# A state-space scan with a signed table from ScalarE, outputs in two parts, and modulation three tiles behind

### What does this kernel compute?

```python
def s5_mixer(zl, zc, ...):
    for d in range(2):                        # forward, backward
        lam_dt, a_bar, b_bar = s5_discretize(a_re[d], a_im[d], log_dt[d], b_re, b_im)
        bul = orient(jnp.einsum('btgp,gnp->btgn', ul, b_bar))     # complex
        ...
        sl = s5_scan(bul.at[:, 0].add(a_bar * h0), a_bar)         # x[t] = a_bar * x[t-1] + bu[t]
        xl_dirs.append(orient(sl))
    ...
    y = jnp.real(jnp.einsum('gpn,btgn->btgp', c_mat, xl_dirs[0] + xl_dirs[1])) + d_mat * u
    y = jax.nn.gelu(y)
    return y * jax.nn.sigmoid(y @ glu_w + glu_b)

mod   = jax.nn.silu(c) @ w_mod[l] + b_mod[l]      # 1024 x 6144 matrix, of which 1024 x 4096 here
mod_c = jax.nn.silu(c_ctx) @ w_mod[l] + b_mod[l]
```

### What was edited?

- ScalarE keeps a signed copy of the imaginary table of each tile, (-ti, +ti), in four buffers. With it DVE multiplies the swapped halves and adds both halves in one operation of 320 columns, twice a tile, where it had an addition and a subtraction of 160.
- The inputs of the last four tiles (12 to 15) use banks 2 and 3. The outputs of the first eight groups need only tiles 0 to 3 and 8 to 11 and use banks 0 and 1; they are issued when the sixth of the eight pairs is scanned. The second half of the outputs is issued in two parts, the forward part before the last pair is done.
- The modulation pieces lag three tiles behind: nine are issued in the loop and seven between outputs, turns and glu. The w_mod loads, the spilled data and gw are put in another order on the queue; the reload of ca follows piece 5, not 10.
- ScalarE makes the copies of the first half (ys), DVE those of the second, each in halves of 64 chunks. The glu products and the final products are cut and ordered to match.

```diff
--- before.py
+++ after.py
@@ -899,7 +899,8 @@
     V.wv0 = A.view(V.w_back + 2176, 2, KT * P)
     V.Km = A.view(V.w_back + 2176 + 2048, S5G, P)
     V.yc = A.view(V.w_back + 2176, S5L, W_MIX)
-    V.ys = A.view(V.w_back, 2, T)
+    V.ys = [[A.view(V.ca_back, HALF), A.view(V.ca_back + 1152, HALF)],
+            [A.view(V.w_back + h * HALF, HALF) for h in range(2)]]
     return V
 
 
@@ -1865,14 +1866,16 @@
     rows = [A.view(H0 + 6 * T + i * HALF, HALF) for i in range(2)]
     pick = A.view(H0 + 7 * T, 2)
     gw = A.view(H0 + 7 * T + 16, 2, W_MIX)
-    sig = A.view(V.ca_back, 2, T)
+    sig = A.view(V.w_back + 2176, 2, T)
+    signed = [A.view(at, 2, NS) for at in (U5C0 + 1024, U5C0 + 1024 + 2 * NS, U5C0 + 1024 + 4 * NS, WR0 + 10368)]
     M_parts = S.first_half[:, 0]
     f32 = lambda v: v.bitcast(F32)
     w_mod = I["w_mod"].rearrange("l (k p) n -> p (l k) n", p=P)
     N_MOD = MOD_N - MOD_H
+    bank_of = [n % 4 for n in range(12)] + [2, 3, 2, 3]
     assert 2 * N_MOD == DT
     with memory(S) as ctx:
-        s = semaphores(nc, S, ctx, "s6", "back back2 gw dve v read out gelu turned2 ys table glu sig zeros m_hi m_lo")
+        s = semaphores(nc, S, ctx, "s6", "back back2 gw dve v read out gelu turned2 ys sign glu sig zeros m_hi m_lo")
         m = semaphores(nc, S, ctx, "mo", "w0 w1 w2 done rowc turned dve zero pick")
         pu = psum(nc, ctx, "s6_u", 2, PSB)
         pv = psum(nc, ctx, "s6_v", 4, PSB)
@@ -1887,16 +1890,15 @@
                     a = (MOD_H + n // 2) * HALF
                     sp.dma_start(ring[n % 3], w_mod[:, HK * (n % 2):HK * (n % 2) + HK, a:a + HALF])\
                         .then_inc(loaded[n % 3], 16)
-                for n in range(2):
-                    load(n)
+                load(0)
                 sp.dma_start(wv1, S.spill[:, V.N_CA:V.N_CA + 4 * T].rearrange("p (r n) -> p r n", r=2)[:, :, T:2 * T])\
                     .then_inc(s.back, 16)
-                load(2)
-                for n in range(3, DT):
+                for n in range(1, DT):
                     load(n)
-                    if n == 10:
+                    if n == 5:
                         sp.dma_start(A.view(V.ca_back, V.N_CA), S.spill[:, 0:V.N_CA]).then_inc(s.back2, 16)
-                sp.dma_start(gw, I["s5_glu_w"].rearrange("l (k p) n -> p (l k) n", p=P)).then_inc(s.gw, 16)
+                    if n == 8:
+                        sp.dma_start(gw, I["s5_glu_w"].rearrange("l (k p) n -> p (l k) n", p=P)).then_inc(s.gw, 16)
 
             @block.gpsimd
             def _(pool):
@@ -1927,44 +1929,35 @@
                         turn_row(q - 1)
 
                 def inputs(n):
-                    if n >= 4:
-                        pe.wait_ge(s.read, n - 3)
+                    before = [i for i in range(n) if bank_of[i] == bank_of[n]]
+                    if before:
+                        pe.wait_ge(s.read, before[-1] + 1)
                     if n == KT:
                         pe.wait_ge(s.back, 16)
                     d, t = n // KT, n % KT
                     for ri in range(2):
                         for e in range(2):
-                            mm = pe.matmul(pv[64 * e:64 * e + 64, n % 4, ri * NS:(ri + 1) * NS],
+                            mm = pe.matmul(pv[64 * e:64 * e + 64, bank_of[n], ri * NS:(ri + 1) * NS],
                                            wvT[d][:, ri, t, 64 * e:64 * e + 64],
                                            V.UT[:, 2 * t + e, S5CC * d:S5CC * d + NS], start=True, stop=True)
                     mm.then_inc(s.v, 1)
 
-                for n in range(4):
-                    inputs(n)
-                pe.wait_ge(m.pick, 3)
-                for n in range(DT - 2):
-                    if n + 4 < DT:
-                        inputs(n + 4)
-                    modulation(n)
-                pe.wait_ge(s.back2, 16)
-                pe.wait_ge(s.table, 1)
-
-                def outputs(half):
-                    for i in range(4):
-                        groups = [8 * half + 2 * i + e for e in range(2)]
-                        o = [pv[:, 2 * half + e, i * P:(i + 1) * P] for e in range(2)]
+                def outputs(half, i, d):
+                    groups = [8 * half + 2 * i + e for e in range(2)]
+                    o = [pv[:, 2 * half + e, i * P:(i + 1) * P] for e in range(2)]
+                    if d == 0:
                         for e in range(2):
-                            pe.matmul(o[e], V.UT[:, groups[e], S5CC:NS], K[:, groups[e], :], start=True, stop=False)
-                        for d in range(2):
-                            t = d * KT + groups[0] // 2
-                            first = S5P if d == 0 else 0
-                            c0 = S5CC - 1 if d == 0 else 1
-                            for ri in range(2):
-                                for e in range(2):
-                                    part = slice(64 * e, 64 * e + 64)
-                                    mm = pe.matmul(o[e], st[part, ri, t, c0:c0 + S5C], ca[ri][part, t, first:first + P],
-                                                   start=False, stop=(d == 1 and ri == 1))
-                    mm.then_inc(s.out, 1)
+                            pe.matmul(o[e], V.UT[:, groups[e], S5CC:NS], K[:, groups[e], :], start=(i == 0 or half == 0),
+                                      stop=False, skip_group_check=True)
+                    t = d * KT + groups[0] // 2
+                    first = S5P if d == 0 else 0
+                    c0 = S5CC - 1 if d == 0 else 1
+                    for ri in range(2):
+                        for e in range(2):
+                            part = slice(64 * e, 64 * e + 64)
+                            mm = pe.matmul(o[e], st[part, ri, t, c0:c0 + S5C], ca[ri][part, t, first:first + P],
+                                           start=False, stop=(d == 1 and ri == 1), skip_group_check=True)
+                    return mm
 
                 def turn_outputs(c):
                     pe.wait_ge(s.gelu, 2 * c + 2)
@@ -1974,21 +1967,58 @@
                                              S.ident)
                         t.then_inc(s.turned2, 1)
 
-                outputs(0)
-                modulation(DT - 2)
-                outputs(1)
-                modulation(DT - 1)
+                def glu(n, k):
+                    ch, h = n // 2, n % 2
+                    return pe.matmul(pv[:, n, :], gw[:, k, ch * P:(ch + 1) * P], V.ys[k][h], start=(k == 0),
+                                     stop=(k == 1), skip_group_check=True)
+
+                LAG = 3
+                for n in range(4):
+                    inputs(n)
+                pe.wait_ge(m.pick, 3)
+                for n in range(12):
+                    if n + 4 < 12:
+                        inputs(n + 4)
+                    if n >= 10:
+                        inputs(n + 2)
+                    if n >= LAG:
+                        modulation(n - LAG)
+                pe.wait_ge(s.back2, 16)
+                pe.wait_ge(s.dve, 8 * 6)
+                for i in range(4):
+                    for d in range(2):
+                        mm = outputs(0, i, d)
+                    if i == 1:
+                        inputs(14)
+                        inputs(15)
+                mm.then_inc(s.out, 1)
+                modulation(12 - LAG)
                 turn_outputs(0)
+                modulation(13 - LAG)
+                pe.wait_ge(s.read, DT)
+                for i in range(4):
+                    outputs(1, i, 0)
+                modulation(14 - LAG)
+                pe.wait_ge(s.dve, 8 * 8)
+                for i in range(4):
+                    mm = outputs(1, i, 1)
+                mm.then_inc(s.out, 1)
+                modulation(15 - LAG)
+                pe.wait_ge(s.gw, 16)
+                pe.wait_ge(s.sig, 4)
+                glu(0, 0)
+                glu(1, 0)
                 turn_outputs(1)
+                modulation(16 - LAG)
+                pe.wait_ge(s.ys, 2)
+                for n in range(2):
+                    glu(n, 1).then_inc(s.glu, 1)
+                for n in range(2, 4):
+                    glu(n, 0)
+                    glu(n, 1).then_inc(s.glu, 1)
+                for n in range(17 - LAG, DT):
+                    modulation(n)
                 turn_row(N_MOD - 1)
-                pe.wait_ge(s.gw, 16)
-                pe.wait_ge(s.ys, 4)
-                for n in range(4):
-                    ch, h = n // 2, n % 2
-                    for k in range(2):
-                        mm = pe.matmul(pv[:, n, :], gw[:, k, ch * P:(ch + 1) * P], V.ys[:, k, h * HALF:(h + 1) * HALF],
-                                       start=(k == 0), stop=(k == 1))
-                    mm.then_inc(s.glu, 1)
 
             @block.scalar
             def _(act):
@@ -2004,14 +2034,11 @@
                         part = slice(32 * j, 32 * j + 2)
                         nc.scalar.activation(rows[q % 2][part, :], pu[part, q % 2, :], ACT.Copy).then_inc(m.rowc, 1)
 
```

(84 more changed lines are left out.)

### Where does the old version spend its time?

The page is one execution under the profiler, slowest core; times in us unless marked ns, Lnnn a source line. Parts: engine busy times, 40 slices in busy tenths (PEclk is TensorE's granted clock), DMA queues, the critical chain, the costliest instruction groups (busy, mean ns, idle before and its releaser), DMA issues. The chain is left out here.

```text
span 2282.2 us, 27307 instructions
## 1 busy us (share of the span) xinstructions
PE 2177.7 (95%) x10681; PEld 1681.0 (74%) x10681; DVE 1378.8 (60%) x2070; ACT 879.1 (39%) x1480; POOL 333.2 (15%) x257
## 2 busy tenths in 40 slices
PE   6999998888999999999999889999999999999999
PEld 3878753567788888888888668996768977444887
DVE  4889759385887655555455685317856287567211
ACT  4454222452662233333434352326544333356110
POOL 1000000221334322220000100005200000364000
PEclk8999989879999999999999999999999999999999
DMA  7556039014524322236534231100131210113331
GB/s 274 161 179 204 19 74 336 24 38 157 148 92 125 97 84 83 84 106 226 190 124 129 66 92 48 38 1 19 65 88 56 56 38 19 74 39 107 83 89 50
DMA packets 232119, 227.29 MB, mean 100 GB/s; under 512 B 19154, under 2 KB 184330, under 8 KB 231064
## 3 DMA queue, kind: packets, MB, share of 16 engines
q1 hardware_dynamic: 204284, 200.76, 28.0%
q10 hardware_dynamic: 24364, 12.21, 1.9%
q0 software_dynamic: 3344, 12.58, 1.5%
HBM read 182.60 MB, written 41.74 MB: 98 GB/s over the span
## 5 line engine op out<-in xcount | busy, mean ns | idle before, releaser
L2550 PE MATMUL bk_in<-t_part,a 128*128 128x512 f32 x1272 | 294.7, 390 | 1.3 <-DVE arena L3025 0.9
L2550 PEld LDWEIGHTS bk_in<-t_part,a 128*128 128x128 f32 x1272 | 238.4, 188 | 53.0 <-issue 3.0
L2569 PE MATMUL bk_in<-hid_part,b_part 128*128 128x512 f32 x1056 | 242.0, 391 | 3.1 <-DVE b_part L2900 3.1
L2569 PEld LDWEIGHTS bk_in<-hid_part,b_part 128*128 128x128 f32 x1056 | 198.0, 188 | 46.3 <-DVE b_part L2900 3.9
L3356 PE MATMUL bk_in<-h_part,sj_part 128*128 128x512 f32 x576 | 136.0, 396 | 6.7 <-DVE h_part L3060 5.3
L1102 PE MATMUL fr_ps<-fr_h,fw 128*128 128x512 f32 x576 | 138.2, 401 | 1.9 <-ACT fw L1342 1.9
L2550 PE MATMUL ml_o<-t_part,a 128*128 128x512 f32 x576 | 135.1, 389 | 0.1
L3356 PEld LDWEIGHTS bk_in<-h_part,sj_part 128*128 128x128 f32 x576 | 108.3, 189 | 33.9 <-issue 6.2
L1102 PEld LDWEIGHTS fr_ps<-fr_h,fw 128*128 128x128 f32 x576 | 110.0, 192 | 28.1 <-ACT fw L1342 2.0
L2550 PEld LDWEIGHTS ml_o<-t_part,a 128*128 128x128 f32 x576 | 108.0, 188 | 22.9 <-issue 0.5
L2633 ACT ACTIVATE a<-s_raw 128x512 fp32r<-128x512 f32 x88 | 55.6, 632 | 166.8 <-PE bk_in L2550 96.9
(11 more groups left out here) (727 smaller groups left out, 4161.6 us busy)
## 6 DMA issues: line engine op xcount, KB each, us to landing
work<-in_w_mod SPq DMA_DIRECT2D x24, 1024.0 KB, 8.2
w_raw<-in_w_ffn_out SPq DMA_DIRECT2D x43, 512.0 KB, 3.8
work<-in_w_in SPq DMA_DIRECT2D x25, 512.0 KB, 4.0
g_raw<-in_w_ffn_in SPq DMA_DIRECT2D x24, 512.0 KB, 4.0
work<-in_w_in ACTq DMA_DIRECT2D x23, 512.0 KB, 3.8
hid_raw<-kept_hid SPq DMA_DIRECT2D x22, 512.0 KB, 5.5
w_raw<-in_w_in SPq DMA_DIRECT2D x20, 512.0 KB, 3.7
work<-in_w_out SPq DMA_DIRECT2D x8, 1024.0 KB, 7.0
```

The lines of the kernel that those rows point to most:

```text
L2550: mm = pe.matmul(bank, ring[n % 4][a][:, k, :], moving[:, b, k, :], start=(opens and k == 0 and j == 0), stop=(k == HK - 1 and j == 2), sk ...
L2569: mm = pe.matmul(pi[:, m, :], w_part[n % 2][:, a, at:at + P], hid_part[k][:, b, :], start=(k == 0 and j == 0), stop=(k == FT - 1 and j == 2))
```

### How long did it take before?

| | |
|---|---|
| time of three runs | 2290.68, 2281.78, 2283.53 us, median 2283.53 |
| the profiled execution's own time | 2283.95 us, its span 2282.2 us |
| busy, whole span: PE, PEld, DVE, ACT, POOL | 2177.7, 1681.0, 1378.8, 879.1, 333.2 us |
| granted TensorE clock, whole span | 0.978 |
| the stage: first input matmul to the end of the last gating product | 346.33 to 433.49 us |
| first DVE operation of the scan, end of its last one | 347.37, 401.0 us |
| from one tile pair to the next, DVE and TensorE | 6.61 us, 5.99 us |
| last modulation piece inside the scan ends | 398.5 us |
| PE: modulation (L1923), 16 pieces of 8 matmuls | 31.6 us |
| PE: inputs (L1937) x128, outputs (L1957 and L1965) x160 | 13.5 us, 16.5 us |
| PE: turned rows (L1913) x64, glu (L1989), turned outputs (L1973) | 8.3 us, 7.1 us, 1.9 us |
| end of the last glu matmul | 431.5 us |
| waits of PE in the stage (brackets of its timeline, after 346.33 us) | 1.23, 2.60, 3.66, 1.59, 0.57 us |

### What was expected?

It took DVE and TensorE as almost equally loaded in the state-space stage, TensorE nearly without a gap after the scans. TensorE waits +2.6, tail +1.8 and slow clock equal summed to +4.4 us, so 2287.5 us, range 2279 to 2295.

### What happened to the run time?

Run time stayed within half a per cent, up by 0.37%.

The changed kernel takes 2292.73 us (median of 8 runs, 2283.5 to 2296.35), the kernel before 2283.41 us (median of 8). The ratio is 1.0037, with a 95% interval of 1.002 to 1.0054: slower by 9.3 us. The profiled execution took 2294.86 us, its span is 2293.1 us.

The account below looks back on a forecast made before the run.

Parts of the forecast that it names:

- The sum: State-space stage: TensorE waits about 12.3 for 9.7 us (+2.6), tail +1.8, slow clock equal, together +4.4 us.
- Starting the outputs earlier takes no work off TensorE: Half the outputs start after six pairs, near 386 us; seven modulation pieces of 1.8 to 1.9 us then follow, formerly two.
- The wait for the gelu, 3.3 us: ScalarE's sixth row copy, ahead of the first gelu, waits for a modulation behind the first outputs: TensorE idles some 3.3 us.
- The wait behind the reload, 2.6 us: The 2.4 MB reload still delays a w_mod piece, about 2.6 us.
- TensorE's waits in all, 12.3 us: TensorE's waits in the state-space stage come to about 12.3 us, where they were 9.7: +2.6.
- the three waits that the prediction names (2.6, 3.3 and 0.9): TensorE's waits for a w_mod piece behind the reload, for the gelu, and at the last row copy and turn.
- The longer end, +1.8 us: The modulation sum and four gating products follow TensorE's end, taking 3.8 us where 2.0 followed it.
- The slow clock, equal: Slow TensorE matmuls after waits cost the same as before, adding nothing to the forecast.
- The 2.2 us saved on DVE: Merging four 160-element operations of a tile pair's eight into four of 320 saves 0.3 us a pair, 2.2 in all.
- The way to the other side, 2279 us with the 3.3 and 2.6 us waits gone: Strongest opposite case: modulation pieces in reserve keep TensorE full, both waits vanish, ending at 2279 us; no separate chance given.

Follow-up runs that it names:

- the signed table alone: The kernel before with only ScalarE's signed copies and DVE's merged 320-element additions; queue order, lag, outputs and glu as before: 2283.24 us, ratio 1.0003.

### Why was the prediction right in the time and its sign, and short in its size?

**The cause.** The change made the kernel 9.3 us slower (ratio 1.0037, 1.002 to 1.0054) because it took no work off TensorE (busy 75.5 us in the stage before, 75.4 us after) and left it waiting longer, 17.8 us for 9.7, with 1.5 us more behind its last matmul. Two orders on other queues account for the loss. The 2.4 MB reload of ca stood ahead of a w_mod piece that TensorE wanted: 5.8 us of wait, where the same order had cost 3.7 us in the kernel before. And the first gelu stood on ScalarE behind a row copy that needed later work of TensorE: 3.3 us, a new wait. With the reload moved ahead alone the stage went from 96.6 to 93.3 us, with the gelu moved ahead alone to 91.5, with both to 86.5, and the kernel to 2280.02 us, level with the kernel before (2282.04 us in the same jobs, ratio 0.9993, 0.9982 to 1.0004). That the two together take back the loss is shown by the measured times; the share of each is read from one trace each. A third cost, the wait of TensorE in the first three tile pairs (7.7 us, where 3.8 stood before), is still in the mended kernel; waits and slow matmuls of the kernel before that are gone from it make up for it.

**The time and its range: held, towards the upper end.** 2287.5 us was forecast, 2279 to 2295, and 2292.73 measured; the chance of 0.86 stood on a time within 0.5%, and it came out 0.37% slower. The sum had +4.4 us (on the median of 2283.53 us that makes 2287.9, not 2287.5); measured were +9.3. So the sign and the kinds of wait were right, and half of the size was missing.

**Starting the outputs earlier takes no work off TensorE: right.** The outputs started 46.0 us into the stage, not 54.8, and five more modulation pieces, at 1.8 us each, had to follow them: 9 us for the 8.8 won.

**The wait for the gelu, 3.3 us: right, in size and cause.** It was worked out from a row copy of 1.8, a table load of 1.3 and a gelu of 1.1 us against 1.0 us of row turn, and the trace has 3.32 us. What the sum left out is its consequence: behind it the turned outputs and a modulation piece took 1.45 and 3.17 us (granted clock 0.62 from 405.1 to 409.6 us), where they took 1.07 and 1.88 us at a granted clock of 1.00 with the gelu moved ahead, so that removing the wait gave 5.1 us. The Trainium skill, page "TensorE: Matmul & The Clock Gate", section "Why this matters for your kernels", warns that idle gaps between bursts of matmuls bring TensorE back to half its clock. By that rule, the trace agrees, with 3.17 against 1.88 us behind this gap.

**The wait behind the reload, 2.6 us: the mis-sized term.** It measured 5.8 us. The prediction gave no working for the 2.6. What the trace shows is that TensorE asked for the piece early and the DMA engines had no room. Two turns of the new loop (n = 8 and 9) have no inputs in them, because tiles 12 and 13 come at n = 10 and 11, so pieces 5 and 6 follow piece 4 at once, and TensorE stands at piece 6 at 375.1 us. Its transfer, issued at 369.8 us behind the reload, was used only at 380.9, with the DMA engines full from 366 to 381 us (412 GB/s). With the reload earlier in the queue TensorE waited 1.1 us for the same piece.

**TensorE's waits in all, 12.3 us: measured 17.8.** 3.2 us of the difference are that term. Another 2.2 lie in the first three pairs, where TensorE waited 4.83 + 1.59 + 1.27 = 7.7 us for DVE to free banks; 12.3 less the three waits that the prediction names (2.6, 3.3 and 0.9) leaves 5.5 for them. Whether a shorter lag wins them back was tried with the modulation one tile behind and the reload early: TensorE started its first piece 5.8 us earlier in the stage, waited 6.9 us for transfers instead, and the stage was 2.5 us longer than with a lag of three and both orders mended (89.0 against 86.5 us).

**The longer end, +1.8 us: right.** 3.5 us follow TensorE's last matmul where 2.0 did, +1.5.

**The slow clock, equal: right in the sum, partly by luck.** Busy time with the slow matmuls is the same within 0.2 us in these two traces. But between kernels with the same 512 matmuls it ran from 72.6 us (both orders mended) to 76.8 us (the signed table alone), which the prediction did not allow for.

**The 2.2 us saved on DVE: right in DVE's own time, and rightly kept out of the sum.** A pair costs 6.34 us after 6.61. With the signed table alone the scans ended 1.9 us earlier and the stage was only 0.4 us shorter, because TensorE, behind a 3.5 us wait for w_mod and three pieces and a row turn slowed by the clock (granted 0.57), started the outputs 3.1 us after the scans' end. The measured time (ratio 1.0003, 0.9989 to 1.0016) would also allow a gain of 1.9 us.

**The way to the other side, 2279 us with the 3.3 and 2.6 us waits gone: right in the waits, not shown to be faster.** The prediction had the pieces in reserve keep TensorE full. They did not; it took two other orders on the queues. With both mended the kernel took 2280.02 us, but the kernel before took 2282.04 us in the same jobs, so it is level (0.9982 to 1.0004), while 2279 against 2283.5 us would be 0.998.

### What carries over to other kernels?

When work is moved between engines that are almost equally loaded, compute the busy time of each of them in the stage before and after: if that of the engine with the least slack does not fall, the change can win only waits and slow matmuls, and each new order on the other engines' queues can cost one. An in-order queue needs the same care as an engine: a 2.4 MB reload goes where the DMA engines would be idle and nobody waits for the next transfer. Here that was the start, where the ring was full and TensorE waited for DVE, and only with the modulation three tiles behind: with a lag of one a piece behind the early reload kept TensorE waiting 4.1 us. And on an engine that is idle two thirds of the time, an instruction that waits for later work must not stand ahead of one that is wanted now.

### What did the runs show of the hardware that was not expected?

The cost of an idle gap of TensorE is its length and the slow matmuls behind it, and the second part is not the same each time. In the changed kernel the piece behind the 3.32 us wait took 3.17 us, in the one with the earlier reload, behind 3.31 us, it took 3.58 us, both against 1.88. The granted clock was 0.58 (406.6 to 409.6 us) in the first and 0.50, the level of 1.2 GHz, in the second (402.1 to 405.5 us). So the two mended waits do not add up: alone they gave 3.3 and 5.1 us, together 10.1. Short waits were followed by slow matmuls too: in the kernel before the outputs behind the 1.59 us wait ran at a granted clock of 0.66 (401.2 to 406.2 us), and with the earlier reload a row turn behind 0.93 us took 1.58 us instead of 1.05. Single microseconds of a stage depend on this, and it can't be said from these runs what decides it.

The reload itself took 15.6 to 16.2 us from issue to landing when it was queued behind the transfers at the start, and 12.0 us behind piece 5. With a lag of three no wait of TensorE for w_mod above 1.1 us followed from the early place.
